# Fourier mixing folded by the symmetry of tokens n and N-n, with its input projection ahead of K and V

### What is the reference?

```python
xg = z[..., OFF_F:OFF_P].astype(jnp.float32).reshape(b, n, FOURIER_GROUPS, FOURIER_GROUP)
xfour = jnp.fft.fft2(xg, axes=(1, 3), norm="ortho").real.astype(z.dtype).reshape(b, n, FOURIER_WIDTH)
o_f = xfour @ w_br_f
...
y = g[:, :, 0] * o_attn + g[:, :, 1] * o_sc + g[:, :, 2] * o_f + g[:, :, 3] * o_p
return y @ w_out
```

### What does the change do?

The latent DFT uses that token N-n meets the same cosine and the negated sine as token n. F is projected ahead of K and V. VectorE then forms the sums `xf[:, 0]` and the differences `xf[:, 1]` of tokens n and N-n for n = 1 to 1023, reading the upper tokens through a reversed access; token 0 is copied, and its difference is zero. The channel transform runs on these 8 tiles: cosine part from the sums, sine part from the differences. The token transform computes frequencies 0 to 1023 (two tiles of 512), with the cosine sum and the sine sum in separate PSUM banks; the middle token 1024 enters as a product of one row with alternating signs, and frequency 1024 is a column of its own (`fn`). ScalarE copies the cosine bank to `tf`, and VectorE writes cosine plus sine to the lower frequencies and cosine minus sine, reversed, to the upper ones. `dftl` has 2 x 8 tiles in place of 4 x 16, of the same size. The context part is computed as before, but from `pbuf`. GpSimd issues four weight loads ahead of K's rotations in place of one.

```diff
+    dftl = dft(SEQ, 512)[0:2, 0:8]
+    alt = np.zeros((128, 513), np.float64)
+    alt[0, 0:512] = (-1.0) ** np.arange(512) / np.sqrt(64.0 * SEQ)
+    alt[:, 512] = (-1.0) ** np.arange(128) / np.sqrt(64.0 * SEQ)
     dftc = dft(CTX, 256)[0]
-    return _bf(cb), _bf(rope), _bf(dftl), _bf(dftc)
...
@@ -329,6 +334,11 @@
 BROFF = [(0, 4), (4, 2), (6, 2), (8, 2)]
 
 
+def dfts_of(l):
+
+    return [("ctx", 0, i) for i in range(2)] * (l < DEPTH - 1) + [("lat", u, i) for u in range(2) for i in range(8)]
+
+
 def plan():
 
     ring, tf, rs, tb, mh, yt = Slots(4), Slots(2), Slots(2), Slots(2), Slots(6), Slots(2)
...
             norm(l, 0, ti)
+        ring.add(("win", l, 1))
         ring.add(("win", l, 0))
         for ti in range(5):
             head("k", l, 0, ti)
-        ring.add(("win", l, 1))
-        for seg in segs_of(l):
-            for ti in tiles_of(seg):
-                for i in range(SEG_N[seg] // 128):
-                    mh.add(("dft", l, ti, i), 2, "m")
+        for t in dfts_of(l):
+            mh.add(("dft", l, *t), 2, "m")
+        for u in range(2):
+            for k in range(2):
+                tf.add(("fa", l, u, k))
         for i in range(2, 8):
...
@@ -536,6 +548,15 @@
 
         def wslot(g):
             return big[:, 4 + 2 * (g % 2):6 + 2 * (g % 2), :].rearrange("p a b -> p (a b)")[:, 0:GSZ * 1024]
+
+
+
+        pflat = pbuf[:, :, :].rearrange("p a b -> p (a b)")
+        xf = bigf[:, 0:4096].rearrange("p (s k n) -> p s k n", s=2, k=2)
+        xcl = bigf[:, 4096:8192].rearrange("p (t k s c) -> p t k s c", t=8, k=2, s=2)
+        xcc = pflat[:, 0:1024].rearrange("p (t k s c) -> p t k s c", t=2, k=2, s=2)
+        alt = pflat[:, 1024:1537]
+        xmid = pflat[0:1, 1538:1794].rearrange("p (k c) -> p k c", k=2)
 
         def br_in(kk, ti):
...
@@ -644,6 +665,9 @@
                 full = full_tiles(l)
                 for ti in range(5):
                     sums(l, 0, ti)
+                for half in range(2):
+                    for ti in full:
+                        proj(("fp", l, half, ti), ("win", l, 1), half, ti, last=(half == 1 and ti == full[-1]))
                 for ti in range(5):
                     proj(("kp", l, ti), ("win", l, 0), 0, ti)
                     head("k", l, 0, ti)
@@ -656,33 +680,52 @@
                                  [(hT[:, k, t * 128:(t + 1) * 128], w[:, k, 128:256]) for k in range(8)])
                     ins.then_inc(*up(acc_done, ("vp", l, g), frees=[("win", l, 0)] if g == 4 else []))
 
-                for half in range(2):
-                    for ti in full:
-                        proj(("fp", l, half, ti), ("win", l, 1), half, ti, last=(half == 1 and ti == full[-1]))
-                for seg in segs_of(l):
-                    n = SEG_N[seg] // 128
-                    t0 = SEG_LO[seg] // 128
-                    for i in range(n):
-                        t = t0 + i
-                        bk = claim("xc", l, t)
-                        pe.wait_ge(at("fx", l, 0, tile_of(t)), at("fx", l, 1, tile_of(t)))
+                if l < DEPTH - 1:
+                    for i in range(2):
+                        bk = claim("xc", l, "ctx", i)
+                        pe.wait_ge(at("fx", l, 0, 0), at("fx", l, 1, 0))
                         for k in range(2):
-                            ins = mm(bk[:, k * 256:(k + 1) * 256],
-                                     [(big[:, 6 + k, t * 128:(t + 1) * 128], cbs(CB_BDCS, 256))])
-                        ins.then_inc(*up(acc_done, ("xc", l, t)))
-                    for ti in tiles_of(seg):
-                        W = CW[ti]
-                        bks = [claim("fo", l, k, ti) for k in range(2)]
-                        for i in range(n):
-                            t = t0 + i
-                            d = mh2_at(("dft", l, ti, i))
-                            pe.wait_ge(at("dft", l, ti, i), at("xcs", l, t))
-                            for k in range(2):
-                                ins = mm(bks[k][:, 0:W], [(xcs[:, t, k, 0, :], d[:, 0, 0:W]), (xcs[:, t, k, 1, :], d[:, 1, 0:W])],
-                                         i == 0, i == n - 1)
-                                if i == n - 1 or k == 1:
-                                    ins.then_inc(*up(acc_done, *([("fo", l, k, ti)] if i == n - 1 else []),
-                                                     frees=[("dft", l, ti, i)] if k == 1 else []))
+                            ins = mm(bk[:, k * 256:(k + 1) * 256], [(big[:, 6 + k, i * 128:(i + 1) * 128], cbs(CB_BDCS, 256))])
+                        ins.then_inc(*up(acc_done, ("xc", l, "ctx", i)))
+                bk = claim("xm", l)
+                pe.wait_ge(at("fx", l, 0, 3), at("fx", l, 1, 3))
+                for k in range(2):
+                    ins = mm(bk[0:1, k * 128:(k + 1) * 128], [(big[:, 6 + k, CTX + 1024:CTX + 1025], cbs(CB_BDCS))])
+                ins.then_inc(*up(acc_done, ("xm", l)))
+                for i in range(8):
+                    bk = claim("xc", l, "lat", i)
+                    pe.wait_ge(at("fold", l))
+                    for k in range(2):
+                        for s in range(2):
+                            ins = mm(bk[:, k * 256 + s * 128:k * 256 + (s + 1) * 128],
+                                     [(xf[:, s, k, i * 128:(i + 1) * 128], cbs(CB_BDCS + s * 128))])
+                    ins.then_inc(*up(acc_done, ("xc", l, "lat", i)))
+                if l < DEPTH - 1:
+                    bks = [claim("fo", l, k) for k in range(2)]
+                    for i in range(2):
+                        d = mh2_at(("dft", l, "ctx", 0, i))
+                        pe.wait_ge(at("dft", l, "ctx", 0, i), at("xcs", l, "ctx", i))
+                        for k in range(2):
+                            ins = mm(bks[k][:, 0:256], [(xcc[:, i, k, s, :], d[:, s, 0:256]) for s in range(2)], i == 0, i == 1)
+                            if i or k:
+                                ins.then_inc(*up(acc_done, *([("fo", l, k)] if i else []), frees=[("dft", l, "ctx", 0, i)] if k else []))
+                for u in range(2):
+                    bks = [[claim("fh", l, u, k, s) for s in range(2)] for k in range(2)]
+                    for i in range(8):
+                        d = mh2_at(("dft", l, "lat", u, i))
+                        pe.wait_ge(at("dft", l, "lat", u, i), at("xcs", l, "lat", i))
+                        for k in range(2):
+                            for s in range(2):
+                                ins = mm(bks[k][s], [(xcl[:, i, k, s, :], d[:, s, :])], i == 0, s == 1 and i == 7)
+                        ins.then_inc(*up(acc_done, frees=[("dft", l, "lat", u, i)]))
+                    for k in range(2):
+                        pe.wait_ge(at("alt", l), at("xmid", l))
+                        mm(bks[k][0], [(xmid[:, k, :], alt[0:1, 0:512])], False, True).then_inc(*up(acc_done, ("fh", l, u, k)))
+                bk = claim("fn", l)
+                for k in range(2):
+                    mm(bk[:, k:k + 1], [(xcl[:, i, k, 0, :], alt[:, 512:513]) for i in range(8)], True, False)
+                    ins = mm(bk[:, k:k + 1], [(xmid[:, k, :], alt[0:1, 0:1])], False, True)
+                ins.then_inc(*up(acc_done, ("fn", l)))
 
                 for ci in range(4, 10):
                     for ti in full:
...
@@ -850,6 +893,9 @@
                 lo, hi = span_of(l)
                 for ti in range(5):
                     norm(l, 0, ti)
+                for half in range(2):
+                    for ti in full:
+                        evac(big[:, 6 + half, cols(ti)], bank("fp", l, half, ti)[:, 0:CW[ti]], ("fp", l, half, ti), ("fx", l, half, ti))
                 for ti in range(5):
                     head("k", l, 0, ti, ("kp", l, ti))
                 for g in range(5):
@@ -859,16 +905,24 @@
                     e.activation(out=VA[:, g * 4:g * 4 + nt, 0:64], in_=v4[:, :, 0, :], func=AF.Identity).then_inc(*up(evac_done))
                     e.activation(out=VA[:, g * 4:g * 4 + nt, 128:192], in_=v4[:, :, 1, :], func=AF.Identity).then_inc(
                         *up(evac_done, ("V", l, g), frees=[("vp", l, g)]))
-                for half in range(2):
-                    for ti in full:
-                        evac(big[:, 6 + half, cols(ti)], bank("fp", l, half, ti)[:, 0:CW[ti]], ("fp", l, half, ti), ("fx", l, half, ti))
-                for seg in segs_of(l):
-                    t0 = SEG_LO[seg] // 128
-                    for t in range(t0, t0 + SEG_N[seg] // 128):
-                        evac(xcs[:, t, :, :, :].rearrange("p k s c -> p (k s c)"), bank("xc", l, t)[:, :], ("xc", l, t), ("xcs", l, t))
-                    for ti in tiles_of(seg):
-                        for k in range(2):
-                            evac(big[:, 6 + k, cols(ti)], bank("fo", l, k, ti)[:, 0:CW[ti]], ("fo", l, k, ti), ("fo-out", l, k, ti))
+                if l < DEPTH - 1:
+                    for i in range(2):
```

(65 more changed lines are left out.)

### What did one profiled run look like?

One profiled execution on the slowest core, in us unless ns is written; L12 is line 12 of the kernel. 1 busy time (PEld: TensorE's weight loads), 2 busy tenths in 40 slices (PEclk: granted clock), 3 DMA queues, 4 the chain that ended last, 5 costly groups with the idle time before them and its releaser, 6 DMA issues.

```text
span 3812.2 us, 45710 instructions; the slowest of 8 cores (3792.9 to 3812.2 us)
## 1 busy us (share of the span) xinstructions
PE 3005.3 (79%) x14492; PEld 1275.4 (33%) x14492; DVE 2020.5 (53%) x2612; ACT 1387.5 (36%) x1976; POOL 411.6 (11%) x446
## 2 busy tenths in 40 slices
PE   3378677788989877798876687788899997888876
PEld 2134322223444423344432334222233332333333
DVE  0501442225656578677687304323366667777774
ACT  2321467783111142221223314788611124222224
POOL 0000110002333210000000001100133330000000
PEclk8599889999989878899897898999999998999986
DMA  8353122211011121211100341100011103111102
GB/s 194 65 130 94 37 51 44 39 24 18 18 35 19 35 50 18 34 29 28 28 13 9 83 138 31 29 1 1 1 35 35 35 19 61 33 34 33 29 1 89
DMA packets 56677, 161.77 MB, mean 42 GB/s; under 512 B 5888, under 2 KB 6912, under 8 KB 54912
## 3 DMA queue, kind: packets, MB, share of 16 engines
q0 software_dynamic: 26784, 95.56, 14.6%
q1 hardware_dynamic: 29664, 63.28, 5.4%
HBM read 245.98 MB, written 8.39 MB: 67 GB/s over the span
## 4 chain that ended last, share of the span: by engine, by line
PE 56%; DVE 14%; ACT 11%; DMA 9%; issue 8%; POOL 1%; DVEq 0%; ACTq 0%; SPq 0%; POOLq 0%
PE ps L566 55%; ACT mreg L903 7%; DMA ring<-wbr 3%; DMA mreg<-dftl 3%; DVE tf L969 3%; ACT pbuf L837 2%; DVE mreg L1007 2%; DVE KTt L1007 2%; DVE mreg L1010 2%; DMA ring<-wmod 2%; DMA big<-x 1%; DVE tb L981 1%; DVE tf L1064 1%; DVE latT L1080 1%; POOL tf L1155 1%
## 5 line engine op out<-in xcount | busy, mean ns | idle before, releaser
L566 PE MATMUL ps<-hT,ring 128*128 128x512 bf16 (+1 forms) x6416 | 1438.3, 381 | 79.3 <-DMA ring<-win 29.4
L566 PEld LDWEIGHTS ps<-hT,ring 128*128 128x128 bf16 x6416 | 643.1, 101 | 804.0 <-issue 156.4
L903 ACT ACTIVATE mreg<-ps 128x1024 bf16<-128x1024 f32 (+1 forms) x584 | 567.3, 1017 | 127.5 <-PE ps L566 126.2
L566 PE MATMUL ps<-big 128*128 128x512 bf16 (+1 forms) x1584 | 354.4, 388 | 185.7 <-DVE big L1114 184.1
L566 PE MATMUL ps<-mreg,VA 128*128 128x512 bf16 (+1 forms) x1168 | 357.5, 388 | 106.4 <-ACT mreg L903 98.4
L837 ACT ACTIVATE pbuf<-ps 128x512 bf16<-128x512 f32 (+1 forms) x396 | 203.2, 591 | 638.3 <-PE ps L566 542.4
L911 ACT ACTIVATE tb<-ps 128x512 bf16<-128x512 f32 (+1 forms) x288 | 165.0, 573 | 716.1 <-PE ps L566 709.8
L1080 DVE SCALAR_TENSOR_TENSOR latT<-ps,vecs,latT 128x512 f32<-128x512 f32 x512 | 341.1, 742 | 0.0
L1123 DVE SCALAR_TENSOR_TENSOR latT<-ps,vecs,latT 128x512 f32<-128x512 f32 x384 | 282.6, 750 | 55.7 <-PE ps L566 20.9
L1092 DVE TENSOR_TENSOR tf<-ps,tb 128x512 f32<-128x512 f32 (+1 forms) x216 | 143.0, 662 | 287.4 <-POOL rs L1194 102.8
L566 PEld LDWEIGHTS ps<-big 128*128 128x128 bf16 x1584 | 161.6, 104 | 378.9 <-issue 221.1
(11 more groups left out here) (82 smaller groups left out, 2357.2 us busy)
## 6 DMA issues: line engine op xcount, KB each, us to landing
mreg<-dftl SPq DMA_DIRECT2D x128, 256.0 KB, 2.9
ring<-wmod POOLq DMA_DIRECT2D x48, 512.0 KB, 10.8
ring<-win POOLq DMA_DIRECT2D x48, 512.0 KB, 6.5
ring<-wup POOLq DMA_DIRECT2D x44, 512.0 KB, 5.2
big<-wdn POOLq DMA_DIRECT2D x12, 1024.0 KB, 8.6
mreg<-rope SPq DMA_DIRECT2D x40, 256.0 KB, 2.7
big<-x SPq DMA_DIRECT2D x4, 2048.0 KB, 12.7
out<-big SPq DMA_DIRECT2D x4, 2048.0 KB, 6.8
```

What stands on the lines that cost most here:

```text
L566: ins = e.matmul(out, a, b, start=start and i == 0, stop=stop and i == n - 1)
L903: e.activation(out=mh2_at(n)[:, :, 0:W], in_=ps[:, b0:b0 + 2, 0:W], func=AF.Exp, scale=0.125).then_inc(*up(exp_done, n, frees=[("s", l, pi ...
```

### What were the times without the change?

| what | value |
| --- | --- |
| three executions | 3811.74, 3932.98, 4020.07 us (median 3932.98) |
| the profiled execution | 3813.74 us, span 3812.2 us (slowest core) |
| spans of the 8 cores | 3792.9 to 3812.2 us |
| mean granted TensorE clock, by core | 0.896 to 0.901 |
| TensorE matmul busy | 3005.3 us (79%) |
| VectorE busy | 2020.5 us (53%) |
| ScalarE busy | 1387.5 us (36%) |
| chain of work that ended last | PE 56%, DVE 14%, ACT 11%, DMA 9%, issue 8% |
| of it, DMA into `mreg` of `dftl` | 3% |
| loads of `dftl` | 128 of 256 KB, 2.9 us from issue to landing (median) |
| layer 0, 229 to 330 us (channel and token transform) | PE busy 72.8 of 101 us, granted clock 0.98, 175 GB/s |
| layer 1, 2162 to 2258 us (the same) | PE busy 69.9 of 96 us, granted clock 0.98, 176 GB/s |

### What was predicted before the run?

The prediction took TensorE to be bound in the Fourier stage by loads of DFT tiles. Its terms summed as 3812 - 135 - 4 + 14 = about 3690 us; it predicted 3700 us, range 3662 to 3815.

### Did it help?

Change in run time: -3.3%.

The changed kernel takes 0.9669 of the time of the kernel before (95% interval 0.9627 to 0.971), so it is 3.3% faster. Its profiled execution took 3685.47 us against 3813.74 us, with spans of 3683.9 and 3812.2 us. The medians of all executions, 3848.36 us of four against 3873.03 us of four, mix in executions in which one die ran at a lower clock, and the ratio leaves these out.

The account below looks back on a forecast made before the run.

Parts of the forecast that it names:

- the main term: Token transform: 16 DFT tiles a layer in place of 64, at 1.41 us each, take 67.5 us off each layer, 135 us in all.
- the stream sets the pace: Fourier stage: loads of DFT tiles through three slots, 1.41 us a tile, hold TensorE, not the four products (1.02 us).
- Channel transform: Channel transform on TensorE: it halves from 4.6 us for 16 tiles, about 2 us less per layer.
- The order of F and K: Ahead of K's heads: F's first half fills the VectorE wait; its second half and the fold cost about 4 us per layer.
- the fold's size: Fold on VectorE: two operations over 2046 elements, 1.5 to 2.5 us each with the reversed operand.
- The sum: Whole kernel: 3812 - 135 - 4 + 14 = about 3690 us.
- middle token, alternating column and first transforms: Fourier stage: these additions cost about 3 us per layer.
- The way in which it could have come to nothing: VectorE's in-order queue: waits of 30 us or more per layer; about 3770 us at 2 us a tile; within 2%: 0.08.

### Why was the prediction right, and which of its terms were off?

**What bounds the Fourier stage, and the main term.** The prediction said that TensorE is held by the stream of DFT tiles, at 1.41 us a tile, and that 16 tiles a layer in place of 64 take 67.5 us off each layer. This is the main cause of the result. The token transform went from 91.7 to 25.5 us in layer 0 and from 90.0 to 23.6 us in layer 1: 66.2 and 66.4 us. That is 132.6 us, and the span is 128.3 us shorter. With the kernel before left as it is, but only every fourth of these tiles loaded, each layer's token transform took 55 us and the wait for tiles was gone.

**The cut of tiles and the cut of products, apart.** The prediction took the tile rate as fixed and drew no line between the two. The runs do. In the second row the kernel before loads every fourth tile and uses it four times; in the third the changed kernel loads each tile four times, once for each of its products. Token transform per layer, and kernel time:

| products, loads per layer | layer 0, layer 1 (us) | kernel (us) |
| --- | --- | --- |
| 256, 64 (before) | 91.7, 90.0 | 3806.5 to 3841.4 |
| 256, 16 | 55.0, 55.3 | 3742.6, 3751.1 |
| 64, 64 | 79.0, 80.8 | 3801.5, 3804.3 |
| 64, 16 (the change) | 25.5, 23.6 | 3684.0 to 3697.0 |

Fewer loads alone take 35 to 37 us off a layer, fewer products alone 9 to 13 us, both 66 us. So "the stream sets the pace" was right, since 24.2 of 25.4 us of TensorE's waiting in layer 1 ended with a load, but the pace was not a rate of the memory: when each load had one product behind it in place of four, a tile came every 1.21 us in place of 1.41, at 210 GB/s in place of 178 to 182. A slot's turn is the load's 2.9 us, the products that hold the slot, and a hand-off, over three slots. With both cut to a quarter the time per tile stayed near what it was: 16 tiles in 22.3 us in layer 1, from 2095.89 to 2118.16, are 1.39 us each (1.51 in layer 0). So the prediction's 1.41 us a tile held because loads and products were cut in the same proportion; for either cut alone it would have been wrong.

**Channel transform.** Predicted 2 us less per layer; measured 3.3 and 3.0 us (8.3 to 5.0, 6.0 to 3.0). The forecast halved the 4.6 us of products; in layer 1 the whole stretch of 6.0 us halved.

**The order of F and K.** The prediction said that F's first half fills the wait for VectorE, but that its second half and the fold ahead of K make each layer 4 us later. That term was wrong: from the norm's first sum to the channel transform the change takes 96.4 us in place of 97.6 in layer 0, and 94.6 in place of 93.6 in layer 1. The error was in part the fold's size. I allowed 1.5 to 2.5 us for each operation with its reversed operand; they took 1.23 and 1.22 us for 2046 elements. The row that I went by, 1.29 us for 2304, is a mean over two shapes: 1.36 us for 2304 elements and 1.23 us for 2048. So the nearest operation without reversal takes just as long. Beside that, F's projections filled waits: in layer 1's stretch TensorE stood idle 33.9 us in place of 36.5, though it was busy 3.7 us longer. With F behind K and V again and all else as in the change, the same stretches took 96.7 and 95.7 us, TensorE waited 2.76 and 3.19 us for the fold, and the way to the first DFT product was 7.4 us longer over both layers.

**The sum.** The Fourier stretches of both layers came to 139 us saved, the prediction's to about 125. Of these 14 us, 8.2 are the order (8 us lost were forecast, and 0.2 us were gained), 3.6 the token transforms (67.5 us a layer less 3 us for middle token, alternating column and first transforms were forecast, and the middle token and frequency 1024 took only about 2 us), and 2.3 the channel transform. That the forecast still came close, 3690 us as its sum and 3700 us as its figure against 3685.5, is luck: these 14 us too few were met by a loss that it did not have, 11.2 us in layer 1 behind the Fourier stage, in code that was not changed.

**Where 5.6 us of it went.** The change claims six PSUM banks fewer per layer, so the round-robin count hands layer 1's first gate product (the first product of the branch stage) the bank that the last attention chunk holds. TensorE then waits 6.01 us for VectorE's division, on each of the eight cores, and on the slowest its next eight products take 3.57 us in place of 1.89. With six banks skipped per layer the wait is gone, and the stretch with layer 1's attention takes 361.5 us, not 367.2. Over the eight cores of all kernels profiled it is 361.3 to 362.1 us with the gate in bank 2 and 365.8 to 368.1 us with it in bank 6.

The other 5.6 us, in the branch stretch, are a difference of two single cores. Over eight cores its median grew from 364.5 to 367.4 us, 2.9 us, while the change itself has 365.9 to 376.7 us in another execution. The longer instances are in the main those with longer waits for the weight loads (12.9 us in the mean after, 7.5 before); why these loads land later stays open. The total time of the kernel with the banks skipped (0.9684 against 0.9673 of the kernel before) does not tell the two apart; the mean span of its cores on dies at a granted clock of 0.893 or more is 3673.6 against 3677.6 us, with ranges that overlap.

**The way in which it could have come to nothing** was that fold, K's heads and recombination, in one in-order queue on VectorE, make TensorE wait 30 us or more a layer. Nothing like it appeared; the recombination (eight operations of 0.68 us a layer) ran beside products that did not need it.

### What carries over to other kernels?

When a stage waits for a stream through few slots, write the turn of a slot as load plus use plus hand-off before crediting a cut: here a quarter of the loads alone gave half of the gain and a quarter of the products alone less than a fifth, while both together gave all. A change in the number of buffer claims moves every later claim of a round robin; look at the first product of each later stage for a new wait. Work put ahead on a queue that others already wait for is free as long as it fills that wait, which a comparison of the same stretch, cut at the same events, shows better than the total time.

### What did the runs show of the hardware?

- TensorE's clock fell to its lower level in a stage of single products with waits between them. With one product per load, it fell in layer 1 after two products, a wait of 3.18 us and two more products, and stayed there through waits of about 1 us: single products took 0.38 us before and 0.58 us from then on. TensorE was busy 37.7 of 80.8 us at a granted clock of 0.53, next to the 0.50 that stands for 1.2 GHz, and a product took 0.57 us in the mean; with four products per load it was busy 65.2 of 90.0 us at 0.98, close to 2.4 GHz, and a product took 0.385 us in the mean. The Trainium skill ("TensorE: Matmul & The Clock Gate", section "Part 1: The HAM clock gate (the "warmup" mystery)") says that the throttled clock is the default and activity releases it. These stretches agree: the waits between single products also make the products themselves slower.
- A wait of 6.01 us was followed by eight products at 3.57 us in place of 1.89, the same two levels.
- VectorE read a reversed bf16 operand at the pace of a forward one: 1.23 and 1.22 us for 2046 elements against 1.23 us for 2048 without reversal. Writing bf16 reversed cost nothing either, with one operand from PSUM: 0.68 us for 512 elements in both directions. The Trainium skill ("Vector Engine (DVE) Microarchitecture Reference", section "5.1 Performance modes — why throughput varies by op and dtype") lets its mode of two results per cycle run with steps of 1 and -1, but lists how the engine streams an operand with a negative step as not measured. These rows agree with that rule, for these shapes.
